# Half of a modulation product moved from f32 weights to split weights with 512 moving columns

## The edit

The shift third of the weights is laid out as 8 slabs for each 512 features, and treated as the later weights are: rounded by ScalarE, split by VectorE. TensorE then holds a 128 x 128 stationary block of conditioning columns (the rounded and the low part of `c` and `c_ctx`, each repeated 32 times) and moves 512 weight columns, once for `w_hi` and once for `w_lo`. The sum for 512 features lies along a row; it is copied to SBUF and turned back to columns by four small products with `pick2`, which also add the rounded and the low part. The scale third stays as it was. Eight shift slabs come first, then 24 pairs (scale, shift), then eight scale slabs. The transposes, their evictions and the modulation of features run between the pairs, and the last two low parts of x move from GpSimd to VectorE. A shift slab's buffer is free after its split, a scale slab's after its products. The core of the diff, with leading blanks cut; the removed lines are in the kernel above:

```diff
+c_rows = nc.alloc_sbuf_tensor_at("c_rows", [P, KT, 4, P // 4], R, offset=H_OFFSET + KT * P * 4)
...
+def shift_place(i):
+    return i if i < 8 else 8 + 2 * (i - 8) + 1
+def scale_place(i):
+    return 8 + 2 * i if i < N_EACH - 8 else N_EACH + i
+def place_free(sp, n):
+    for i in range(N_EACH):
+        if shift_place(i) == n:
+            sp.wait_ge(shift_lo, 2 * i + 2)
+        if scale_place(i) == n:
+            sp.wait_ge(scale_mm, i + 1)
+FIRST_TURN = 2
+def turns_at(p):
+    return range(2 * (p - FIRST_TURN), 2 * (p - FIRST_TURN) + 2) if 0 <= p - FIRST_TURN < KT // 2 else ()
...
+        for n in range(N_MOD):
+            if n >= NRAW:
+                place_free(sp, n - NRAW)
+            sp.dma_start(raw[:, n % NRAW, :], src_mod(n)).then_inc(raw_ready[n % NRAW], 16)
+        for n in range(NRAW):
+            place_free(sp, N_MOD - NRAW + n)
+            sp.dma_start(raw[:, n, :], src_a(n)).then_inc(raw_ready[n], 16)
...
-        with loop(pool, KT) as k:
+        with loop(pool, KT - 2) as k:
...
+        def shift_round(i):
+            m = shift_place(i)
+            raw_wait(act, (None, m))
+            for x, half in enumerate(HALVES):
+                if i >= 2:
+                    act.wait_ge(shift_mm, 2 * (i - 2) + x + 1)
+                act.activation(w_hi[i % 2][:, half], raw[:, m % NRAW, half], ACT.Copy).then_inc(shift_hi, 1)
+        def rounded(k):
+            act.wait_ge(affine, k + 1)
+            act.activation(x_hi[:, k, :], xT[:, k, :], ACT.Copy).then_inc(x_round, 1)
...
+        square(0)
+        for i in range(8):
+            shift_round(i)
+            if i in (1, 3, 5):
+                square((i + 1) // 2)
...
+        for p in range(N_EACH - 8):
+            shift_round(8 + p)
+            if p % 8 == 0:
+                act.wait_ge(shift_mm, 2 * (p + 8))
+                if p:
+                    act.wait_ge(shift_tr, p // 8)
+                act.activation(srow[:, :], PS[:, 6 + p // 8 % 2, :], ACT.Copy).then_inc(shift_row, 1)
+            for k in turns_at(p - 1):
+                if k % 2 == 0:
+                    act.wait_ge(tr, k + 1)
+                    act.activation(xT[:, k, :], PS[:, k % 4, :], ACT.Copy).then_inc(tr_out, 1)
+            if p % 2 == 1 and p >= 5:
+                rounded((p - 5) // 2)
...
+        step(dve.tensor_copy(c_hi[:, :, :], csilu[:, :, :]))
+        step(dve.tensor_tensor(c_lo[:, :, :], csilu[:, :, :], c_hi[:, :, :].bitcast(F), ALU.subtract))
+        for a, part in enumerate((c_hi, c_lo)):
+            i = dve.tensor_copy(c_rows[:, :, 2 * a:2 * a + 2, :],
+                                part[:, :, :].bitcast(F)[:, :, :, None].broadcast_to([P, KT, 2, P // 4]))
+        i.then_inc(rows_c, 1)
...
+        def shifts(c):
...
+            dve.wait_ge(shift_tr, c + 1)
+            four = slice(4 * c, 4 * c + 4)
+            dve.tensor_tensor(mk[:, four, 0, :], PS[:, 6 + c % 2, 0:8].rearrange("p (k w) -> p k w", w=2),
+                              biases[:, four, 0][:, :, None].broadcast_to([P, 4, 2]), ALU.add).then_inc(shifted, 1)
...
+        def modulate(k):
+            dve.wait_ge(scale_mm, 2 * k + 2)
+            i = dve.tensor_tensor(mk[:, k, 1, :], PS[:, 4 + k % 2, 0:P].rearrange("p (w c) -> p w c", w=2)[:, :, 0],
+                                  biases[:, k, 1:2].broadcast_to([P, 2]), ALU.add)
+            i.then_inc(scaled, 1)
...
+        for i in range(8):
+            shift_split(i)
+            if i in (0, 2, 4, 6):
+                ask(i // 2)
...
         for t in range(4):
             dve.wait_ge(rms_given, t + 1)
             step(dve.reciprocal(ms[:, t, 3:4], ms[:, t, 2:3]))
             dve.tensor_scalar(xs[:, t, :], xs[:, t, :], ms[:, t, 3:4], None, ALU.mult).then_inc(normed, 1)
         dve.wait_ge(small, 64)
...
+        step(dve.tensor_tensor(pick2[:, :], ident[:, 0:64:32], ident[:, 64:P:32], ALU.add))
...
+        for p in range(N_EACH - 8):
+            shift_split(8 + p)
+            if p % 8 == 1:
+                shifts(p // 8)
+            for k in turns_at(p - 1):
+                if k % 2 == 1:
+                    dve.wait_ge(tr, k + 1)
+                    dve.tensor_copy(xT[:, k, :], PS[:, k % 4, :]).then_inc(tr_outv, 1)
+            if p % 2 == 0 and p >= 4:
+                modulate((p - 4) // 2)
...
+        for k in range(KT - 2, KT):
+            dve.wait_ge(x_round, k + 1)
+            dve.tensor_tensor(x_lo[:, k, :], xT[:, k, :], x_hi[:, k, :].bitcast(F), ALU.subtract)
...
+        def shift(i):
+            for k in range(2):
+                pe.wait_ge(shift_lo, 2 * i + k + 1)
+                if i % 8 == 0 and k == 0 and i >= 16:
+                    pe.wait_ge(shifted, i // 8 - 1)
+                col = slice(k * 512, (k + 1) * 512)
+                kk = 2 * (i % 8) + k
+                rows = c_rows[:, kk, :, :].rearrange("p w c -> p (w c)")
+                pe.matmul(PS[:, 6 + i // 8 % 2, :], rows, w_hi[i % 2][:, col], start=(kk == 0), stop=False)
+                pe.matmul(PS[:, 6 + i // 8 % 2, :], rows, w_lo[i % 2][:, col], start=False, stop=(kk == KT - 1))\
+                    .then_inc(shift_mm, 1)
+        def turn_rows(c):
+            pe.wait_ge(shift_row, c + 1)
+            pe.wait_ge(small, 64)
+            for b in range(4):
+                last = pe.matmul(PS[:, 6 + c % 2, 2 * b:2 * b + 2], srow[:, b * P:(b + 1) * P], pick2[:, :],
+                                 start=True, stop=True)
+            last.then_inc(shift_tr, 1)
+        def scale(i):
+            k, half = i // 2, i % 2
+            if half == 0 and k >= 2:
+                pe.wait_ge(scaled, k - 1)
+            m = scale_place(i)
+            raw_wait(pe, (None, m))
+            for j in range(8):
+                last = pe.matmul(PS[:, 4 + k % 2, 0:P], raw[:, m % NRAW, j * P:(j + 1) * P],
+                                 cc[:, 8 * half + j, :, :].rearrange("p w c -> p (w c)"),
+                                 start=(half == 0 and j == 0), stop=(half == 1 and j == 7))
+            last.then_inc(scale_mm, 1)
...
+        for i in range(8):
+            shift(i)
         pe.wait_ge(silu_c, 1)
...
+    w_mod = i["w_mod"][0]
+    shift_w, scale_w = token_slabs(w_mod[:, 0:D]), feature_slabs(w_mod[:, D:2 * D])
+    mixed = np.stack([scale_w[0:24], shift_w[8:32]], axis=1).reshape(48, P, SLAB)
...
+        "w_mod_s": np.concatenate([shift_w[0:8], mixed, scale_w[24:32]]), "w_gate_s": feature_slabs(w_mod[:, 2 * D:3 * D]),
```

More of the change, by code:

```diff
@@ L422, in peer_block_kernel @@
                 ab = buf("ab", [P, KT, 2], F, ph)
+                c_hi = buf("c_hi", [P, KT, 2], R, ph)
+                c_lo = buf("c_lo", [P, KT, 2], R, ph)
+                pick2 = buf("pick2", [P, 2], F, ph)
+                srow = buf("srow", [P, 512], F, ph)
+                c_rows = nc.alloc_sbuf_tensor_at("c_rows", [P, KT, 4, P // 4], R, offset=H_OFFSET + KT * P * 4)
                 x_in = [sem(f"x_in{i}") for i in range(4)]
                 c_in = sem("c_in")
-                exp_c, silu_c, sq, rms_asked, rms_given, normed, tr, tr_out, tr_outv, lam_asked, lam_given, mod_out, affine, x_round = (
-                    sem(n) for n in ("exp_c", "silu_c", "sq", "rms_asked", "rms_given", "normed", "tr", "tr_out", "tr_outv",
-                                     "lam_asked", "lam_given", "mod_out", "affine", "x_round"))
+                exp_c, silu_c, rows_c, sq, rms_asked, rms_given, normed, tr, tr_out, tr_outv, lam_asked, lam_given = (
+                    sem(n) for n in ("exp_c", "silu_c", "rows_c", "sq", "rms_asked", "rms_given", "normed", "tr", "tr_out", "tr_outv",
+                                     "lam_asked", "lam_given"))
+                shift_hi, shift_lo, shift_mm, shift_row, shift_tr, shifted, scale_mm, scaled, affine, x_round = (
+                    sem(n) for n in ("shift_hi", "shift_lo", "shift_mm", "shift_row", "shift_tr", "shifted", "scale_mm", "scaled",
+                                     "affine", "x_round"))
+                N_EACH = N_MOD // 2
+                def shift_place(i):
[11 more added lines that the diff above has]
+                    return range(2 * (p - FIRST_TURN), 2 * (p - FIRST_TURN) + 2) if 0 <= p - FIRST_TURN < KT // 2 else ()
                 with stage() as blk:
@@ L431, in _ @@
                         sp.dma_start(cin[:, :, :], io["c_cols"]).then_inc(c_in, 16)
-                        load_slabs(sp, src_mod, 0, 0, NRAW)
-                        load_slabs(sp, src_mod, 0, NRAW, N_MOD)
-                        load_slabs(sp, src_a, base["a"], 0, NRAW)
+                        for n in range(N_MOD):
[5 more added lines that the diff above has]
+                            sp.dma_start(raw[:, n, :], src_a(n)).then_inc(raw_ready[n], 16)
                     @blk.gpsimd
@@ L456, in _, with square @@
                         act.sem_inc(hi_ready, 2 * N_MOD)
-                        for t in range(4):
+                        def square(t):
                             act.wait_ge(x_in[t], 16)
@@ L464, in _ @@
```

(90 more changed lines are left out.)

## What the kernel has to compute

```python
shift, scale, gate = jnp.split(jax.nn.silu(c) @ wm + bm, 3, axis=-1)
shift_c, scale_c = jnp.split(jax.nn.silu(c_ctx) @ wm[:, :2 * D_MODEL] + bm[:2 * D_MODEL], 2, axis=-1)
hx = rmsnorm(h, norm_g[layer]) * (1.0 + scale[:, None]) + shift[:, None]
hc = rmsnorm(ctx, norm_g[layer]) * (1.0 + scale_c) + shift_c
proj = hx @ wi
```

## The kernel as it stood

| | |
|---|---|
| time, median of 3 | 2975.7 us |
| lowest and highest | 2968.87 and 2984.15 us |
| span of the profiled execution, first to last instruction | 2970.5 us |
| TensorE products, busy | 2876.4 us (97%) |
| weight loads, busy | 2517.6 us (85%) |
| VectorE, ScalarE, GpSimd, busy | 1670.4, 1346.6, 594.6 us |
| granted TensorE clock, mean | 0.990 |

### One profiled run, no edit

How to read it: one execution, slowest core, us unless ns; L and a number is a source line. 1 busy time by engine, 2 the same in 40 slices (tenths; PEclk the granted TensorE clock), 3 DMA queues, 4 the chain that set the end, 5 groups by cost and what they waited for, 6 DMA issues and landing times.

```text
span 2970.5 us, 52481 instructions
## 1 busy us (share of the span) xinstructions
PE 2876.4 (97%) x16728; PEld 2517.6 (85%) x16728; DVE 1670.4 (56%) x3240; ACT 1346.6 (45%) x2548; POOL 594.6 (20%) x478
## 2 busy tenths in 40 slices
PE   7999999999988999999999999999999999999997
PEld 7987878888767988997999988888887888888886
DVE  3143244323457546776787855555555766666666
ACT  2132244322455545455544455555554555555553
POOL 1100000001000000000000677787731111111110
PEclk9999999999999999999999999999999999999999
DMA  7842345637435655555555777787877666666674
GB/s 264 285 148 86 93 149 170 195 94 319 135 107 163 202 163 183 164 166 182 189 166 176 184 177 191 186 191 189 191 204 249 219 218 216 216 214 219 217 242 145
DMA packets 183618, 554.44 MB, mean 187 GB/s; under 512 B 53856, under 2 KB 53888, under 8 KB 180464
## 3 DMA queue, kind: packets, MB, share of 16 engines
q1 hardware_dynamic: 137088, 498.15, 53.9%
q0 software_dynamic: 45872, 51.01, 7.4%
q10 hardware_dynamic: 576, 4.19, 0.4%
HBM read 532.16 MB, written 21.10 MB: 186 GB/s over the span
## 4 chain that ended last, share of the span: by engine, by line
PE 50%; DVE 1%; ACT 0%; DMA 0%; issue 0%; ACTq 0%; DVEq 0%; SPq 0%
PE PS L1968 12%; PE PS L162 11%; PE PS L164 11%; PE PS L163 11%; PE PS L1970 6%; DMA raw<-in_v 0%; DVE w_lo L153 0%; PE PS L1939 0%; DVE hb L2307 0%; DVE stats L2282 0%; DVE hb L2279 0%; DVE hb L2305 0%; PE PS L256 0%; DVE wj_lo L2027 0%; ACT w_hi L146 0%
## 5 line engine op out<-in xcount | busy, mean ns | idle before, releaser
L153 DVE TENSOR_TENSOR w_lo<-raw,w_hi 128x512 fp32r<-128x512 f32 x1690 | 1169.7, 714 | 838.9 <-ACT w_hi L146 832.0
L146 ACT ACTIVATE w_hi<-raw 128x512 fp32r<-128x512 f32 x1690 | 1025.2, 629 | 861.3 <-PE PS L164 797.9
L1968 PE MATMUL PS<-h,w_hi 128*128 128x512 f32 x1504 | 523.2, 392 | 2.0 <-DVE w_lo L153 2.0
L1881 POOL DMA_INDIRECT g_dram<-gt,spot x256 | 411.6, 1608 | 347.5 <-DVE gt L2230 237.3
L1970 PE MATMUL PS<-h,w_lo 128*128 128x256 f32 x1504 | 421.8, 280 | 0.0
L162 PE MATMUL PS<-w_hi,wj_hi 128*128 128x512 f32 x1024 | 399.9, 391 | 4.1 <-DVE wj_lo L2027 4.1
L163 PE MATMUL PS<-w_lo,wj_hi 128*128 128x512 f32 x1024 | 399.4, 390 | 0.0
L164 PE MATMUL PS<-w_hi,wj_lo 128*128 128x512 f32 x1024 | 399.4, 390 | 0.0
L1968 PEld LDWEIGHTS PS<-h,w_hi 128*128 128x128 f32 x1504 | 282.0, 187 | 64.3 <-DVE w_lo L153 2.4
L1970 PEld LDWEIGHTS PS<-h,w_lo 128*128 128x128 f32 x1504 | 285.1, 190 | 0.0
L162 PE MATMUL PS<-h,w_hi 128*128 128x256 f32 x800 | 228.3, 285 | 6.5 <-DVE w_lo L153 2.9
(11 more groups left out here) (346 smaller groups left out, 4353.4 us busy)
## 6 DMA issues: line engine op xcount, KB each, us to landing
raw<-in_u_s SPq DMA_DIRECT2D x256, 512.0 KB
raw<-in_v SPq DMA_DIRECT2D x256, 512.0 KB
raw<-in_w_in_s SPq DMA_DIRECT2D x112, 512.0 KB
raw<-in_w_mod_s SPq DMA_DIRECT2D x64, 512.0 KB
raw<-in_w_in_a SPq DMA_DIRECT2D x64, 512.0 KB
raw<-in_w_in_b SPq DMA_DIRECT2D x64, 512.0 KB
raw<-in_w_out_s SPq DMA_DIRECT2D x64, 512.0 KB
raw<-in_w_gate_s SPq DMA_DIRECT2D x32, 512.0 KB
```

The lines of the kernel that those rows point to most:

```text
L146: act.activation(w_hi[m % 2][:, half], raw[:, m % NRAW, half], ACT.Copy).then_inc(hi_ready, 1)
L153: dve.tensor_tensor(w_lo[m % 2][:, half], raw[:, m % NRAW, half], w_hi[m % 2][:, half].bitcast(F), ALU.subtract).then_inc(lo_ready, 1)
L1881: pool.indirect_dma_start(g_dram, bass.IndirectOffsetOnAxis(spot[:, t, h, k:k + 1], 0), gt[:, t, h, k:k + 1], None, compute_op=ALU.add).th ...
L1968: pe.matmul(PS[:, 6 + j % 2, :], w_hi[m % 2][:, c], h_both[:, kk, :, :].rearrange("p a t -> p (a t)"), start=(kk == 0), stop=False)
```

## Forecast, written ahead of the run

The prediction took TensorE to bound the opening stage, with transfers close behind. It summed 5 + 3 - 4 - 3 to a gain of 1 to 4 us in 2976, and predicted 2973 us, range 2962 to 2983.

## On the chip

Run time went up by 0.94%.

| | before | after |
|---|---|---|
| median, five executions each | 2980.57 us | 3004.5 us |
| lowest to highest | 2968.87 to 2984.16 us | 2997.63 to 3008.57 us |
| ratio, 95% interval | | 1.0094 [1.0073, 1.0116] |
| span of the profiled execution | 2970.5 us | 3003.3 us |

The kernel became slower: by 24 us between the medians, and by 0.94%, about 28 us, by the ratio, which is not the quotient of the two medians. The loss lies in the first stage: the first product of the next stage starts at 177.44 us and not at 149.86 us, 27.6 us later, and the last product of line 163 that reads `x_lo`, much later, starts 27.7 us behind as well (701.5 us against 673.8 us). The two profiled spans differ by another 5 us after that, less than the 15 us by which executions of the kernel before differ among themselves.

The account below looks back on a forecast made before the run.

Parts of the forecast that it names:

- TensorE saves about 5 us: Opening stage: 59.9 us of records removed, 50.9 us of 512-column products and 3.7 us of small turning products added.
- A few waits of about 1 us each return 2 to 4 us: Where transposes, evictions and modulation meet in the opening stage, short waits were to give back 2 to 4 us.
- The strongest way to the other side: Two buffers and three engines in a ring delay each of 24 pairs 0.5 us: about 2985 us; slower overall had 0.07.
- No new limit: In the pairs, transfers would need 1.05 MB in about 3.46 us, 303 GB/s, under the opening's 340, with little slack.
- The normalizations ahead of the ninth split: Four VectorE normalizations of about 1.4 us, covered by one 1.9 us scale slab, make TensorE wait about 4 us.
- the 3 us that were put down as gained at the end and after the transposes: About 1 us gained at the end, two last low parts going to VectorE, and a 2 us wait after the transposes gone.

## Afterwards

### Why the prediction was wrong

**The cause of the measured outcome.** In the first stage TensorE waited ten times, 26.9 us in all, for a PSUM bank (a part of the memory that TensorE's sums go to), because VectorE read the bank out only behind other work. The scale sums alternate between two banks. The step that frees one stood in VectorE's queue behind the split of a weight slab that was loaded only after the scale slab two places earlier had been multiplied. With this step, and the rest of the modulation of its feature group, moved ahead of the split, the ten waits were gone, the next stage began 28.8 us earlier and the kernel took 1.0001 [0.9982, 1.002] times the time of before, against 1.0094 as changed. With four banks in place of two for the later sums, which covers six of the ten waits, it took 1.0031 [1.0017, 1.0045]. The first changes only the order on VectorE, the second only the banks; what they share is when a bank comes free.

**"TensorE saves about 5 us": mis-sized.** The prediction charged each 512-column product 0.398 us, the mean length of a record in the next stage. Records of successive products overlap: they start 0.233 us apart at the full clock. 128 products are therefore 29.8 us of TensorE at that clock, not 50.9, and half of the f32 products (59.9 us) goes, so that TensorE had about 26 us less to do at the full clock, the turning products (32 records at no more than 0.117 us) included. A busy time that equals count times mean length is a warning here: it adds up lengths that overlap with the products of other lines. The Trainium skill, "Perfetto Trace Analysis", section "Tensor Engine Instruction", says that the end of such a record is estimated, from the size of the instruction and a delay of the SBUF memory, and not observed; the trace agrees, with records of 0.40 us that start 0.233 us apart.

**"A few waits of about 1 us each return 2 to 4 us": the step that failed.** Measured were ten waits for the bank, 26.9 us. The place was roughly right, where modulation meets the pairs, but 1 us a wait leaves out what stands ahead of the modulation step. The wait is the length of everything that stands ahead of that step in VectorE's queue, and what that waits for in turn. From the end of one scale slab at 91.2 us to the bank at 98.94 us were two loads (the slab was there at 96.9), a rounding and a split of together about 2 us. The waits were of 1.11 to 4.15 us and came at every second pair, past the end of the transposes.

**"The strongest way to the other side", 2985 us with 0.5 us more in each pair: right in kind, too small.** The forecast did not say which two buffers it meant; the two that counted were the PSUM banks of the scale sums, and the ring through queue, ScalarE, VectorE and TensorE did make the pairs wait, 26.9 us over the 24 of them, or 1.1 us a pair. In addition TensorE's granted clock fell in the pairs to 0.86 on average, since it idled for 2 to 4 us at a time: scale products took 74.8 us where 59.9 us would have done at the full clock. With TensorE kept busy by useless products through six of the waits the clock of the pairs rose to 0.93, the next stage began only 7.3 us earlier and the kernel still took 1.0075 [1.0049, 1.0102]; with the freeing step moved the clock of the pairs was 0.93 as well, and the kernel took 1.0001. So the clock is a consequence of lesser weight. The Trainium skill, "TensorE: Matmul & The Clock Gate", section "What's actually happening", says that the clock of the array is halved or full by how busy TensorE has been lately; the trace agrees, with scale slabs of 3.41 to 3.68 us after seven of the ten waits and of 1.95 to 2.03 us for the slab behind each of these.

**"No new limit" from the transfers: it rested on the mis-sized saving.** The forecast had a pair of slabs (1.05 MB) take 3.46 us of TensorE and need 303 GB/s, under the 340 GB/s of the opening. At 0.233 us for a 512-column product and 0.117 us for a record of an f32 product the pair takes about 2.8 us at the full clock and would need about 375 GB/s (an estimate from these starts), more than the 340 GB/s of the opening. The changed kernel did not come to that: it moved 200 GB/s over the pairs, with gaps of up to 4 us without a transfer, and it was the delay of single loads that was part of the row that set the pace. With the freeing step moved it was 265 GB/s, and the waits for split weights were 27.8 us; what sets those was not tried.

**What was right, and the smaller gains.** The normalizations ahead of the ninth split cost a wait of 4.46 us, where 4 were forecast. Of the 3 us that were put down as gained at the end and after the transposes, the wait at the end gave 0.5 (4.5 to 4.0 us), and the wait after the transposes came back among the ten for the bank.

**The sum.** The first stage up to the first product of the next one, before and as changed (us, then TensorE, its weight loads, VectorE, ScalarE, GpSimd, granted TensorE clock, DMA share, GB/s):

```profile
0.00:149.86 149.86, 126.68 (x1089) 125.15 (x1089) 34.17 (x94) 28.81 (x44) 22.90 (x24) 0.98 0.79 272
0.00:177.44 177.44, 122.41 (x736) 108.07 (x737) 76.49 (x169) 65.10 (x112) 20.39 (x22) 0.90 0.67 230
```

TensorE's waits rose by 31.8 us, from 23.2 us (16.2 for slabs, 2.5 for a bank, 4.5 at the end) to 55.0 us (26.9 for the bank, 23.5 for split weights, 4.0 at the end, 0.6 for a slab), and its busy time fell by 4.3 us, from 126.7 to 122.4. Together that is 27.5 of the 27.6 us by which the stage grew. So of the 26 us of work that went, only about 4 are left as time: the scale products took 14.9 us more than at the full clock, and the shift and turning products about 7 us more. Nearly all of the latter lies in the first 33 us, where 32 shift products, most of them 0.42 us apart, kept TensorE busy for 14.0 us and not for 7.5. With the freeing step moved TensorE was busy 11.6 us less than before and waited 10.1 us more (33.3 us, of which 27.8 for split weights, 12.0 of them for the first slab), so that kernel lies in the range of the forecast without bearing out its sum. Whether more slab buffers would turn these waits into time was not tried.

### What to carry to other kernels

When a product moves to a form that needs two more engines, write down for each buffer and each PSUM bank which instruction frees it and what stands ahead of that instruction in its engine's queue; the step that frees comes before work that waits for a load. A loop through load, rounding, split and bank takes the sum of their delays, however idle each engine is. And read the price of a matmul from the distance of starts, not from the length of records.

### What the runs showed of the hardware

A product of 512 columns of fp32r (the type of the split weights), with a weight load of 0.19 us before each, starts every 0.233 us at 2.4 GHz and about every 0.42 us at 1.2 GHz. A wait of 4.15 us was followed by a scale slab at half speed (3.68 us, granted clock 0.54 over it) and then by a slab at full speed (1.95 us). The length of the wait alone did not settle it: after waits of 2.13 and 2.24 us the slab took 3.41 and 3.42 us, after one of 2.72 us it took 2.05 us. In a stretch of 2 us the transfers reached 383 GB/s in the pairs and 445 GB/s in the opening of the kernel before (8 to 10 us), whose mean over the first 20 us was 340 GB/s; a peak is to be set against a peak.
